# A two-layer decoder trunk on one core: norms applied behind the transposes, output projections in another order, the second layer's weight splits moved

**Profile.** How to read it: one execution, slowest core, us unless ns; L and a number is a source line. 1 busy time by engine, 2 the same in 40 slices (tenths; PEclk the granted TensorE clock), 3 DMA queues, 4 the chain that set the end, 5 groups by cost and what they waited for, 6 DMA issues and landing times.

```text
span 1522.8 us, 20929 instructions
## 1 busy us (share of the span) xinstructions
PE 1471.9 (97%) x7935; PEld 1237.2 (81%) x7935; DVE 1190.7 (78%) x1211; ACT 973.8 (64%) x947; POOL 128.2 (8%) x151
## 2 busy tenths in 40 slices
PE   7999999999978999999999999999999999999997
PEld 3788789999756988888888888888888888888886
DVE  6883545455684798898898889889889889888987
ACT  4324354444451777777787787787777778778775
POOL 1751300000544000000000000000000000000000
PEclk9999999999999999999999999999999999999998
DMA  8434655344342499999999999999999999999992
GB/s 240 124 48 178 237 201 180 139 139 138 111 166 98 178 356 366 342 358 365 371 332 365 371 335 356 375 338 357 364 341 359 365 371 330 366 372 334 355 376 92
DMA packets 193090, 425.97 MB, mean 280 GB/s; under 512 B 14002, under 2 KB 23088, under 8 KB 192944
## 3 DMA queue, kind: packets, MB, share of 16 engines
q1 hardware_dynamic: 192736, 425.23, 78.2%
q10 hardware_dynamic: 304, 0.06, 0.0%
HBM read 421.67 MB, written 1.05 MB: 278 GB/s over the span
## 4 chain that ended last, share of the span: by engine, by line
PE 89%; DVE 5%; ACT 4%; issue 1%; POOL 1%; ACTq 0%; DVEq 0%
PE bank L413 75%; PE bank L513 3%; PE bank L433 2%; PE bank L466 2%; PE bank L849 2%; PE bank L861 1%; DVE w_lo L1733 1%; ACT work L1321 1%; PE bank L656 1%; DVE work L1726 1%; PE bank L567 1%; ACT work L1203 1%; DVE w_lo L1886 0%; PE bank L549 0%; PE bank L680 0%
## 5 line engine op out<-in xcount | busy, mean ns | idle before, releaser
L1886 DVE TENSOR_TENSOR w_lo<-ring,w_hi 128x2048 fp32r<-128x2048 f32 x342 | 779.9, 2289 | 104.6 <-ACT w_hi L1469 104.0
L1469 ACT ACTIVATE w_hi<-ring 128x2048 fp32r<-128x2048 f32 x342 | 651.9, 1918 | 125.5 <-PE bank L413 124.6
L413 PE MATMUL bank<-w_hi,xg_hl 128*128 128x512 f32 x1792 | 557.1, 392 | 0.2 <-issue 0.2
L413 PEld LDWEIGHTS bank<-w_hi,xg_hl 128*128 128x128 f32 x1792 | 332.8, 188 | 67.5 <-issue 0.4
L413 PE MATMUL bank<-w_lo,xg_hl 128*128 128x512 f32 x896 | 349.4, 390 | 0.0
L413 PE MATMUL bank<-w_hi,at_hl 128*128 128x512 f32 x896 | 277.5, 391 | 0.0
L413 PEld LDWEIGHTS bank<-w_lo,xg_hl 128*128 128x128 f32 x896 | 168.2, 188 | 35.8
L413 PEld LDWEIGHTS bank<-w_hi,at_hl 128*128 128x128 f32 x896 | 167.0, 188 | 34.0
L413 PE MATMUL bank<-w_lo,at_hl 128*128 128x512 f32 x448 | 174.5, 389 | 0.0
L1783 DVE TENSOR_TENSOR fpart_hl<-ring,fpart_hl 128x1024 fp32r<-128x1024 f32 x66 | 80.7, 1225 | 90.8 <-ACT fpart_hl L1384 90.4
L1384 ACT ACTIVATE fpart_hl<-ring 128x1024 fp32r<-128x1024 f32 x66 | 69.7, 1059 | 98.2 <-PE bank L413 98.2
(11 more groups left out here) (235 smaller groups left out, 1213.4 us busy)
## 6 DMA issues: line engine op xcount, KB each, us to landing
ring<-in_l_moe_w_gate SPq DMA_DIRECT2D x58, 2048.0 KB, 7.8
ring<-in_l_moe_w_up SPq DMA_DIRECT2D x57, 2048.0 KB, 7.8
ring<-in_l_moe_w_down SPq DMA_DIRECT2D x56, 2048.0 KB, 7.8
ring<-in_l_ffn_w_gate SPq DMA_DIRECT2D x5, 2048.0 KB, 8.8
ring<-in_l_ffn_w_up SPq DMA_DIRECT2D x5, 2048.0 KB, 8.9
ring<-in_l_ffn_w_down SPq DMA_DIRECT2D x5, 2048.0 KB, 7.7
ring<-in_l_w_in SPq DMA_DIRECT2D x4, 2048.0 KB, 8.4
ring<-in_l_w_out SPq DMA_DIRECT2D x4, 2048.0 KB, 8.1
```

Source lines behind the costliest of these rows:

```text
L413: last = mm(p, lhsT=xs[a], rhs=ws[b], start=start and q == 0, stop=stop and q == 2, **kw)
L1469: ac(w_hi(n), at(e_slot(q) * SLOT + j * HALF, HALF), ACT.Copy).then_inc(S("hi"), 1)
L1886: tt(LO[e_slot(q)][:, j * HALF:(j + 1) * HALF], at(e_slot(q) * SLOT + j * HALF, HALF), w_hi(n).bitcast(fp), ALU.subtract).then_inc(S("lo"), 1)
```

**Timings so far.**

- Time, median of 3 runs: 1524.78 us (1522.99 to 1525.23)
- The profiled execution: its time and its span: 1524.49 us, 1522.8 us
- TensorE products busy: 1471.9 us (97%)
- VectorE, ScalarE, GpSimd busy: 1190.7 us, 973.8 us, 128.2 us
- Idle time of TensorE, 0 to 100 / 100 to 160 / 160 to 200 / 200 to 225 us: 13.6 / 2.4 / 6.0 / 1.6 us
- Idle time of TensorE, 260 to 445 / 445 to 475 / 475 to 520 us: 6.8 / 10.2 / 0.8 us
- Experts, 700 to 1400 us: TensorE busy, granted clock, DMA share: 700.0 us, 1.00, 0.98
- An expert weight of 2,048 KB, from issue to landing: 7.8 us
- The DMA queue's two waits for TensorE, 520 to 1500 us: 596.3 us and 282.7 us

**Computes.**

```python
def swiglu(h, w_gate, w_up, w_down):
    return (jax.nn.silu(h @ w_gate) * (h @ w_up)) @ w_down

# layer 0
h = rms_norm(x, mix_norm); proj = h @ w_in                  # 1024 x 1024
x = x + concat([s5_mixer(proj[..., :768], ...), memory_attention(proj[..., 768:], mem, ...)]) @ w_out
x = x + swiglu(rms_norm(x, ffn_norm), *ffn)                 # dense, width 2816
# layer 1
kv = shared_kv(x, kv_norm, w_k, w_v, k_gain)                # 4 heads of 64
h = rms_norm(x, mix_norm); proj = h @ w_in
x = x + concat([moba_attention(proj[..., :768], *kv, ...), memory_attention(...)]) @ w_out
x = x + moe_swiglu(rms_norm(x, ffn_norm), router, ...)      # top 2 of 8 experts, width 3584
```

**Patch.** The kernel's opening: the coefficient transposes and the scan's input transposes are put elsewhere among the products, and two waits come later. Both output projections: their first half is multiplied for both token blocks together, block by block of the inputs (`wide` takes lists), and the second half one token block after the other. Between them stand the transposes of the columns that are complete (`flip_cols`). The dense part is multiplied with rows that lack the norm's factor. The factor `rs` goes to the gate ahead of its silu (spread over 128 partitions as `RSB` by a product with ones) and to the residual. In layer 1 the halves of `wout1b` are made by ScalarE and VectorE behind the attention instead of by GpSimd within it, and three parts of the first expert's weights are split ahead of the norm; the router reads transposed raw columns `HTF`, and its ranking handles both token blocks at once.

```diff
         def w_hi(n):
-            return HI[:, (n + 1) % NH]
+            return HI[:, (n + 2) % NH]
...
-            def wide(name, tag, h, m, bank, xs, stage, ahead=None):
-
-                if m == 0:
+            def wide(name, tag, h, ms, banks, xs, stage, ahead=None, done=None):
+
+                if ms[0] == 0:
                     item(name)
                 ws = weight_halves(name)
-                p = unit(pe, (tag, h, m), bank)
+                ps = [unit(pe, (tag, h, m), b) for m, b in zip(ms, banks)]
                 for k in range(KT):
-                    if ahead and h == 0 and m == 0:
+                    if ahead:
                         ahead(k)
-                    if m == 0 and k % 2 == 0:
-                        pe.wait_ge(S(stage + "_lo"), 4 * h + k // 2 + 1)
-                    last = three(p[:, :], [x[:, k, m * P:(m + 1) * P] for x in xs], [w_[:, k * 512:(k + 1) * 512] for w_ in ws],
-                                 k == 0, k == KT - 1)
-                ready(last, (tag, h, m))
-                item_done[name] = item_done[name + "_hi"] = units[(tag, h, m)]
+                    if ms[0] == 0 and k % 2 == 0:
+                        pe.wait_ge(S(stage + "_lo"), (4 * h if done is None else done) + k // 2 + 1)
+                    for m, p in zip(ms, ps):
+                        last = three(p[:, :], [x[:, k, m * P:(m + 1) * P] for x in xs],
+                                     [w_[:, k * 512:(k + 1) * 512] for w_ in ws], k == 0, k == KT - 1)
+                        if k == KT - 1:
+                            ready(last, (tag, h, m))
+                item_done[name] = item_done[name + "_hi"] = units[(tag, h, ms[-1])]
...
+            idle_products(5, 12)
...
             pe.wait_ge(S("u5_dve"), STEPS // 2)
-            for n in range(3):
-                p = unit(pe, ("Ug", n), n)
-                for a in range(16):
-                    g = n * 16 + a
-                    last = nc.tensor.transpose(p[:, a * CHUNKS:(a + 1) * CHUNKS], U5[:, g], ident[CHUNKS:2 * CHUNKS, CHUNKS:2 * CHUNKS])
-                ready(last, ("Ug", n))
-
-            pe.wait_ge(S("s5_w"), 12)
             for n in range(12):
+                if n % 4 == 0:
+                    p = unit(pe, ("Ug", n // 4), n // 4)
+                    for a in range(16):
+                        g = n * 4 + a
+                        last = nc.tensor.transpose(p[:, a * CHUNKS:(a + 1) * CHUNKS], U5[:, g], ident[CHUNKS:2 * CHUNKS, CHUNKS:2 * CHUNKS])
+                    ready(last, ("Ug", n // 4))
+                if n == 0:
+                    pe.wait_ge(S("s5_w"), 12)
                 ri, jq = n // 6, n % 6
                 p = unit(pe, ("Bm", n), 4 + n % 2)
                 for a in range(4):
                     last = transpose(p[:, a * P:(a + 1) * P], Wt[:, ri, jq * 4 + a])
                 ready(last, ("Bm", n))
 
-            for n in range(12):
-                read_out(pe, ("Bm", n))
             for n in range(3):
                 read_out(pe, ("Ug", n))
             vb = [unit(pe, ("V", n), n) for n in range(3)]
             for j in range(PAIRS):
+                if j % 4 == 0:
+                    for ri in range(2):
+                        read_out(pe, ("Bm", 6 * ri + j // 4))
...
-            for m in range(TM):
-                read_out(pe, ("q0T", m))
-                read_out(pe, ("mkT", 0, m))
             proj_kv("memkv1", MT[1], "mkv1", (6, 7))
...
                 ready(last, ("glu", n))
+                if n == 0:
+                    for m in range(TM):
+                        read_out(pe, ("q0T", m))
+                        read_out(pe, ("mkT", 0, m))
...
-            for h, name in enumerate(("wout0a", "wout0b")):
+            def flip_cols(tag, q, b, parts):
+
+                p = unit(pe, ("T" + tag, q), b)
                 for m in range(TM):
-                    wide(name, "wout0", h, m, 2 * h + m, (CTH0, HTHL[:, 1]), "wout0", state_space_and_memory)
+                    read_out(pe, parts[m])
+                    for k in (2 * q, 2 * q + 1):
+                        last = transpose(p[:, (k % 2) * T + m * P:(k % 2) * T + (m + 1) * P], XS[:, m, k * P:(k + 1) * P])
+                ready(last, ("T" + tag, q))
+
+            wide("wout0a", "wout0", 0, (0, 1), (0, 1), (CTH0, CTL0), "wout0", state_space_and_memory)
             mem_keys(1, (6, 7))
-
-            def rows_to_cols(tag, src=None, parts=()):
-
-                if src is None:
-                    src = HS
-                    pe.wait_ge(S("rows_" + tag), TM)
-                for key in parts:
-                    read_out(pe, key)
-                for q in range(4):
-                    p = unit(pe, ("T" + tag, q), q)
-                    for k in (2 * q, 2 * q + 1):
-                        for m in range(TM):
-                            last = transpose(p[:, (k % 2) * T + m * P:(k % 2) * T + (m + 1) * P],
-                                             src[:, m, k * P:(k + 1) * P])
-                    ready(last, ("T" + tag, q))
-
-
-            idle_products(5, 24)
-            rows_to_cols("f0")
-            idle_products(5, 7)
-            for q in range(4):
-                read_out(pe, ("Tf0", q))
+            wide("wout0b", "wout0", 1, (0,), (4,), (CTH0, CTL0), "wout0")
+            for q in range(2):
+                flip_cols("f0", q, 6 + q, [("wout0", 0, m) for m in range(TM)])
+            wide("wout0b", "wout0", 1, (1,), (5,), (CTH0, CTL0), "wout0")
+
             st[0] += len(f_last)
             for n, (kind, c, j) in enumerate(fparts):
                 nf = FCH[c] // P
@@ -732,12 +733,23 @@
                     pe.wait_ge(S("hid_lo"), c + 1)
                     if c == 0:
                         acc = [unit(pe, ("ffn", b), 4 + b) for b in range(4)]
+                if n == 1:
+                    for q in range(2, 4):
+                        flip_cols("f0", q, 4 + q, [("wout0", 1, m) for m in range(TM)])
+                if n == 4:
+                    pe.wait_ge(S("ones_f"), 1)
+                    pe.wait_ge(S("dg"), 1)
+                    p = unit(pe, "rsb", 6)
+                    for m in range(TM):
+                        last = mm(p[:, m * P:(m + 1) * P], lhsT=ONESF, rhs=DG[:, m], start=(m == 0), stop=True, skip_group_check=True)
+                    ready(last, "rsb")
...
                 if kind == "d":
-                    for m in range(TM):
-                        for b in range(2):
-                            end = c == len(FCH) - 1 and j == nf - 1
+                    end = c == len(FCH) - 1 and j == nf - 1
+                    for x0 in range(2):
+                        for x1 in range(2):
+                            m, b = (x1, x0) if end else (x0, x1)
                             last = three(acc[2 * b + m][:, :], [HIDHL[:, c % 2, x, j, m * P:(m + 1) * P] for x in range(2)],
                                          [w_[:, b * 512:(b + 1) * 512] for w_ in hl], c == 0 and j == 0, end)
...
+                        if c == 0 and kind == "g" and k % 2 == 0:
+                            read_out(pe, ("Tf0", k // 2))
...
-            rows_to_cols("kv", XS, [("ffn", b) for b in range(4)])
-            pe.wait_ge(S("ct_kv_act"), 2)
-            pe.wait_ge(S("ct_kv_dve"), 2)
-            proj_kv("kv", CT, "kv", (4, 5))
+            for q in range(4):
+                flip_cols("kv", q, q, [("ffn", q // 2 * 2 + m) for m in range(TM)])
+            proj_kv("kv", CT, "kv", (4, 5), lambda k: pe.wait_ge(S("ct_kv_act" if k < 4 else "ct_kv_dve"), k % 4 // 2 + 1))
...
-            for h, name in enumerate(("wout1a", "wout1b")):
-                for m in range(TM):
-                    wide(name, "wout1", h, m, 2 * h + m, (HTHL[:, 0], HTHL[:, 1]), "wout1",
-                         lambda k: pe.wait_ge(S("a1_ct"), k + 1))
-
-            idle_products(7, 6)
-            rows_to_cols("f1", XS, [("wout1", h, m) for h in range(2) for m in range(TM)])
-            idle_products(7, 7)
+            wide("wout1a", "wout1", 0, (0, 1), (0, 1), (HTHL[:, 0], HTHL[:, 1]), "wout1",
+                 lambda k: pe.wait_ge(S("a1_ct"), k + 1))
+            wide("wout1b", "wout1", 1, (0,), (2,), (HTHL[:, 0], HTHL[:, 1]), "wout1b", None, 0)
+            for q in range(2):
+                flip_cols("f1", q, 6 + q, [("wout1", 0, m) for m in range(TM)])
+            wide("wout1b", "wout1", 1, (1,), (3,), (HTHL[:, 0], HTHL[:, 1]), "wout1b", None, 0)
+            idle_products(2, 3)
+            for q in range(2, 4):
+                flip_cols("f1", q, q - 2, [("wout1", 1, m) for m in range(TM)])
+
+            idle_products(2, 5)
+            pe.wait_ge(S("ld_router"), 16)
+            p = unit(pe, "router", 4)
             for q in range(4):
                 read_out(pe, ("Tf1", q))
-            pe.wait_ge(S("ld_router"), 16)
-            p = unit(pe, "router", 4)
-            for m in range(TM):
-                for k in range(KT):
-                    last = mm(p[:, m * NE:(m + 1) * NE], lhsT=HT[:, k, m * P:(m + 1) * P], rhs=ROUT[:, k],
```

(166 more changed lines are left out.)

8 lines of the change are left out of this document (2 added, 6 removed).

**Predicted.** TensorE's queue was taken as the bound, with three holes in it. The terms 9.5 + 4.5 + 11.5 + 3.5 - 1 = 28 us less gave 1497 us, range 1488 to 1507.

**Outcome.** The edit saved 1.5% of the run time.

The new kernel takes 1501.89 us (median of 4 runs, 1500.26 to 1503.08) against 1525.01 us for the kernel before, run beside it: a ratio of 0.9854, 95% interval 0.9841 to 0.9866, so 23.1 us less. The forecast was 28 us less, 1497 us. The profiled spans are 1501.4 us and 1522.8 us.

What follows compares the result with a forecast made beforehand.

Steps and rivals of the forecast that it cites:

- Layer 0's boundary: Between layer 0's output projection and the dense part: TensorE's 11.4 us hole shrinks to about 1 us of transposes, 9.5 us gained.
- The gate's additional multiply: In the dense part: it lengthens the one open hand-over after the first gate and up pair, costing 1 us.
- The strongest argument for a slower kernel: Extra multiply and late row factor stall TensorE some 5 us at each of six dense chunks: 1527 us; slower 0.02.
- Ahead of keys and values: Ahead of the key and value projection: a 5.7 us hole, about 1 us of transposes stays, 4.5 us gained.
- From the last output product to the first expert: Layer 1's output projection to first expert product: 25.3 us falls to 14.3 us, so 11 us gained.
- Residual, transposes and router: Part kept of the stretch between layer 1's output projection and the first expert product: 4 us.
- Ranking and placing: Part kept of the stretch ahead of the first expert product, two ranking passes becoming one: 5 us.
- the gather: Part kept of the stretch ahead of the first expert product: 3.84 us.
- the copies: Part kept ahead of the first expert product, which waits for half its gather's copies: 1.5 us.
- The second attention: Taking the last output weights' halves from GpSimd, which made them within this attention, gives perhaps 0.5 us.
- The opening: Kernel's start: a 1.7 us wait for memory query and key copies, copy ping-pong before the scan, filled start: 3.5 us gained.
- The experts: Expert stage: takes nothing back; transfers land in 7.8 us, their queue waits for TensorE; starts earlier at the same pace.

**Why the direction was right and the size too large.**

**Where the 23.1 us come from.** The new kernel takes 1501.89 us against 1525.01 us (ratio 0.9854, 0.9841 to 0.9866), because TensorE's holes at stage boundaries closed. No single part carries all of it. In the traces the gain is 14.9 us up to the first dense product, 3.5 us ahead of the key and value products, 4.3 us in the second attention (some 1.6 us of them the clock) and 5.3 us between the last output projection and the first expert; the dense stage gives back 5.2 us and the stretch behind the key and value products 1.1 us. With the norm alone put back ahead of the transposes at layer 0's boundary the first dense product came 10.4 us later, the dense stage became 5.2 us shorter, and the kernel took 1507.6 us. With the last output weights' halves alone put back on GpSimd it took 1505.6 us, with the first expert's splits alone put back behind the norm 1507.0 us.

**Layer 0's boundary, forecast at 9.5 us after 1 us of transposes: nearly right.** The norm put back moves the first dense product by 10.4 us. Off that go 0.9 us of transposes and 0.45 us for the product that spreads the factor, both now among the dense products: 9.1 us. Not all of the 14.9 us belong to it. Up to the start of the output projection the kernel is 1.9 us earlier, and the projection itself takes 29.7 us at full clock instead of 31.1 us at 0.95. Of five other runs with the new order three took 31.2 to 31.3 us at 0.94 and two 29.7 us at full clock. So these 1.4 us are the luck of one execution and not a property of the change.

**The gate's additional multiply, forecast at 1 us: right in place and size, but its consequence was missed.** The wait at the one open hand-over grew from 1.62 to 2.87 us, 1.25 us. Without the multiply it was 1.62 us again and no other chunk got shorter. Behind the longer wait the clock fell: the next gate and up chunk took 25.7 us where it otherwise takes 23.1 us, at a granted clock of 0.88, and three of four traces with that wait show a fall. So the dense stage gives back 0.9 + 0.45 + 1.25 + 2.6 = 5.2 us. The strongest argument for a slower kernel, a stall of 5 us in each of six chunks, did not happen: at the later hand-overs TensorE has the down products of the chunk before to do, and waits for nothing.

**Ahead of keys and values, forecast at 4.5 us: 3.5 us, of which 2.4 us last.** The first product starts 1.59 us behind the last dense one instead of 5.05 us. But from there to the attention's first logits it takes 35.25 to 35.27 us in all seven traces with the new order, instead of 34.17 us. TensorE waits 1.7 us there for VectorE's halves of the next weights, before 0.5 us: ScalarE's squares for the norm (2.2 us) now stand behind its gains, when the key and value products already run, and the halves come out later against TensorE. The forecast took the hole by itself and did not ask what the engines behind it still had to do.

**From the last output product to the first expert, forecast at 11 us (25.3 to 14.3): 5.3 us. This is the step that failed most.** The mechanism was right: the splits had held the ranking, and with them put back the stretch is 23.6 instead of 20.05 us. The terms were too small. Residual, transposes and router were put at 4 us and took 6.7 us (478.48 to 485.16): the router's 32 small passes alone run for 3.9 us and had taken 3.7 us before, which the forecast's own trace shows. Ranking and placing were put at 5 us and took 8.7 us (485.16 to 493.89), the gather took the 3.87 us of the forecast, the copies 0.8 instead of 1.5 us. The clock makes 2.9 us of the excess:

```profile
485.00:488.50 3.50, 3.50 (x17) 3.50 (x18) 2.71 (x14) 0.22 (x1) 0.00 (x0) 0.50 1.05 386
488.50:490.60 2.10, 2.10 (x13) 2.10 (x11) 0.20 (x2) 0.00 (x0) 0.00 (x0) 0.50 1.05 386
490.60:493.70 3.10, 3.10 (x16) 3.10 (x17) 2.42 (x10) 1.91 (x1) 0.00 (x0) 0.50 0.13 48
```

These are the new kernel's windows (length, then PE, PEld, DVE, ACT and POOL busy, the granted clock, DMA share, GB/s). TensorE is busy all the time, and has been since 455.5 us, yet the granted clock is 0.50, the lower of its two levels (1.2 GHz), from 484.1 to 494.4 us. The idle products that should bridge the ranking take 3.6 us for 16 passes, and end after VectorE is done. The clock fell in this place in every trace, in the kernel before as well (504.2 to 507.6 us). What differs is how long: in the run with the last output weights' halves back on GpSimd and in the one without the factor on the gates, which have the same router code, it was full again after 3.4 us, and the stretch took 17.17 us; in the new kernel's trace and two others it stayed low for 10.2 us, and the stretch took 20.0 to 20.1 us. Against the kernel before, whose clock was low for 3.4 us too, the change thus gains some 8 us here, and 5.3 us in an execution with the long stretch of low clock. What decides between the two is open. With the idle products around the ranking taken out the gather started 2.7 us earlier but ran 1.6 us longer, and the clock was full again as late as with them (16.1 and 15.9 us behind the last output product). The Trainium skill says in "TensorE: Matmul & The Clock Gate", under the heading on the clock gate, that this gate lets through either half of the pulses or all of them, and that the default is the throttled level. On the two levels the traces agree: a pass of the idle products takes 0.235 us here, and 0.129 us where the clock was full again in the two runs with 17.17 us.

**The second attention, forecast at 0.5 us for the moved weight halves: 4.3 us, of which 2.65 us are the change: the largest gain left out.** The forecast put the moved halves at a small sum and overlooked what GpSimd did to VectorE. With the halves back on GpSimd the attention takes 44.2 us instead of 40.4 us, and VectorE's 32 multiplies 473 ns instead of 362 ns. Up to a point ahead of the clock's fall in both traces the difference is 2.65 us; the rest of it goes with the clock, low for 10.2 us there and 3.4 us in the new kernel. In the kernel before the clock was low for 3.4 us twice within the attention (from 429.1 and from 466.6 us), in the new kernel once, and in three other traces with the halves moved not at all: these take 38.9 us. So 3.4 us of low clock cost some 1.5 us here, and one such stretch more is the rest of the 4.3 us. The Trainium skill, "SBUF — State Buffer", section "Who interferes with whom", states that VectorE and GpSimd share one pair of ports, which such multiplies can use, and that the loser is blocked while the other's instruction runs; the traces agree as far as these multiplies and the small products of two inputs get longer with GpSimd's casts and subtractions beside them, while VectorE's 16 reciprocals take 162 ns with and without. Who held the ports when is not seen in them.

**The opening, forecast at 3.5 us: 1.9 us in this pair of traces, and not known better than to some 3 us.** The six other runs with the new opening reach the output projection at 154.6 to 157.7 us, the new kernel at 154.9, the kernel before at 156.8: from 2.2 us earlier to 0.9 us later. In the new kernel's trace TensorE did reach the scan's first products 6.5 us earlier (79.8 to 73.3 us). Then it waited 2.1 us for the next operands and 2.8 us for a transfer: the state matrix goes out in 16 pieces, issued one after the other over 12.65 us from 97.05 us on, plus 5 to 6 us to land. Beside this chain TensorE's saved time counts only in part.

**The experts, forecast to keep their pace: right.** They take 1002.87 us against 1002.63 us, though their transfers are busy 98% of the time in the profile before.

**What to carry to other kernels.**

Close a boundary by transposing and multiplying what is complete and putting a row factor on the result, and price it by the whole chain of every engine up to the next wait, not by the hole alone. When work moves off GpSimd, look at the mean duration of VectorE's instructions beside it. Any wait that grows, and any run of small products, should be priced twice, at full and at half clock of TensorE. And before two traces are compared, their stretches of low clock should be laid side by side: here they moved single stages by 1.3 to 2.9 us, as much as some of the effects that were looked for.

**What the runs showed of the hardware.**

- TensorE's clock fell while the engine was busy without a gap: behind the router's small passes (8 columns) the granted clock was 0.50 from 484.1 to 494.4 us. In two other runs of the same code it was full again after 3.4 us, which makes a difference of 2.9 us between executions. Taking out the 15 idle products around the ranking, which left TensorE busy for 6.3 of the 10.2 us, did not change how long the clock was low.
- Behind a wait of 2.87 us in the dense stage the next chunk took 25.7, 25.7, 24.4 and 23.1 us in four traces; behind one of 1.62 us it was slowed in none of three. A wait of the same length thus costs from nothing to 2.6 us more than itself.
- GpSimd's casts and subtractions over 512 columns lengthened VectorE's multiplies over 256 columns from 362 to 473 ns and its products over 2 columns from 162 to 250 ns; its reciprocals over 2 columns stayed at 162 ns.
